# Keys of the last twelve token tiles as columns, in groups of four tiles, in a hybrid attention and convolution block

**Profile.** One profiled execution on the slowest core, in us unless ns is written; L12 is line 12 of the kernel. 1 busy time (PEld: TensorE's weight loads), 2 busy tenths in 40 slices (PEclk: granted clock), 3 DMA queues, 4 the chain that ended last, 5 costly groups with the idle time before them and its releaser, 6 DMA issues.

```text
span 422.2 us, 5426 instructions; the slowest of 8 cores (417.1 to 422.2 us)
## 1 busy us (share of the span) xinstructions
PE 401.1 (95%) x2052; PEld 338.3 (80%) x2052; DVE 271.5 (64%) x449; ACT 202.8 (48%) x307; POOL 82.2 (19%) x117
## 2 busy tenths in 40 slices
PE   1999999999999999999999999999999989997994
PEld 1999987888888888888878888888888778796683
DVE  1887968999977856425351364443378987958352
ACT  3757847626534433433930343332263886875110
POOL 0030203502000000205110040111110367554100
PEclk9999999999999999999999999999999999999999
DMA  7999925455546625821220532222102014185011
GB/s 187 321 282 344 309 102 192 156 186 175 190 149 210 229 65 161 306 73 55 99 100 2 184 116 100 99 99 83 70 0 99 2 49 130 73 271 205 23 50 50
DMA packets 17513, 59.06 MB, mean 140 GB/s; under 512 B 1872, under 2 KB 2512, under 8 KB 17232
## 3 DMA queue, kind: packets, MB, share of 16 engines
q1 hardware_dynamic: 16768, 57.42, 40.0%
q10 hardware_dynamic: 720, 1.30, 1.3%
HBM read 54.52 MB, written 4.19 MB: 139 GB/s over the span
## 4 chain that ended last, share of the span: by engine, by line
PE 77%; DVE 6%; ACT 5%; DMA 5%; issue 5%; POOL 1%; SPq 0%; DVEq 0%; POOLq 0%; ACTq 0%
PE banks L1543 65%; PE banks L1572 4%; PE banks L1616 3%; PE banks L1728 3%; DMA conv_back<-conv_spill 2%; DVE scores L1187 2%; DMA own_all<-own_first 2%; DVE probs L1217 1%; PE banks L1748 1%; DMA late_raw<-w_late 1%; DVE late_lo L1040 1%; ACT conv_out L687 1%; ACT scores L833 1%; ACT probs_t L843 1%; ACT x_hi L656 0%
## 5 line engine op out<-in xcount | busy, mean ns | idle before, releaser
L1543 PE MATMUL banks<-kv_hi,x_hi 128*128 128x512 f32 x256 | 100.9, 394 | 0.0
L1543 PE MATMUL banks<-kv_lo,x_hi 128*128 128x512 f32 x256 | 99.8, 390 | 0.0
L1543 PE MATMUL banks<-kv_hi,x_lo 128*128 128x512 f32 x256 | 99.7, 390 | 0.0
L1543 PEld LDWEIGHTS banks<-kv_lo,x_hi 128*128 128x128 f32 x256 | 48.1, 188 | 10.3
L1543 PEld LDWEIGHTS banks<-kv_hi,x_lo 128*128 128x128 f32 x256 | 48.1, 188 | 9.7
L1543 PEld LDWEIGHTS banks<-kv_hi,x_hi 128*128 128x128 f32 x256 | 48.1, 188 | 9.6
L1040 DVE TENSOR_TENSOR w_lo<-w_raw,w_hi 128x1024 fp32r<-128x1024 f32 x36 | 43.4, 1223 | 15.5 <-ACT w_hi L641 15.4
L1120 DVE SCALAR_TENSOR_TENSOR conv_out<-conv_in,small,conv_out 128x256 f32<-128x256 f32 x120 | 48.8, 475 | 0.0
L706 ACT CAST keys<-banks 64x512 fp32r<-64x512 f32 x32 | 18.6, 582 | 62.5 <-PE banks L1616 62.1
L641 ACT CAST w_hi<-w_raw 128x1024 fp32r<-128x1024 f32 x35 | 36.1, 1047 | 21.9 <-DMA w_raw<-w_early 21.8
L948 POOL TENSOR_SCALAR mean_sq<-ssq 128x1 f32<-128x1 f32 x16 | 9.3, 579 | 185.1 <-ACT rows_late L661 104.3
(11 more groups left out here) (173 smaller groups left out, 709.2 us busy)
## 6 DMA issues: line engine op xcount, KB each, us to landing
w_raw<-w_early SPq DMA_DIRECT2D x35, 512.0 KB, 4.9
x_raw<-x_cols SPq DMA_DIRECT2D x16, 512.0 KB, 3.4
late_raw<-w_late SPq DMA_DIRECT2D x12, 512.0 KB, 4.4
rows_late<-x_rows SPq DMA_DIRECT2D x11, 512.0 KB, 4.9
kv_raw<-w_early SPq DMA_DIRECT2D x8, 512.0 KB, 15.4
rows_early<-x_rows SPq DMA_DIRECT2D x5, 512.0 KB, 4.9
b_raw<-w_early SPq DMA_DIRECT2D x4, 512.0 KB, 16.8
gate_spill<-gate_piece SPq DMA_DIRECT2D x4, 512.0 KB, 5.5
```

The costliest lines, as they stand in the source:

```text
L1543: done = nc.tensor.matmul(out, a, w, start=first and part == 0, stop=last and part == 2)
```

**Old kernel.**

| | before |
|---|---|
| median of 3 runs | 425.97 us (424.89 to 473.18) |
| profiled execution, its own time | 424.0 us |
| its span, slowest core | 422.2 us |
| TensorE matmul busy | 401.1 us (95%) |
| TensorE weight loads busy | 338.3 us (80%) |
| VectorE busy | 271.5 us (64%) |
| ScalarE busy | 202.8 us (48%) |
| VectorE, low half of a weight chunk or token tile | 1223 ns each |
| VectorE, low half of a tile's keys, two operations | 689 ns each |
| transposes of key rows | 64, 9.6 us busy |
| chain that ended last | PE 77%, DVE 6%, ACT 5%, DMA 5%, issue 5% |

**Reference program.**

```python
h = rmsnorm(x, norm_pre_g)                    # x: 2048 tokens x 1024
u_c, z_c, q, k, v, z_a, g = split_cols(h @ w_in)
y_c = conv_branch(u_c, z_c, ...)              # GLU, causal conv of 31 taps, layernorm, swish, projection
# per head (4 heads, 2 maps of 64): scores = q k^T / 8 - slope |t - s|, block-causal mask
# p = softmax(map 0) - lambda * softmax(map 1);  o = rmsnorm(p @ v)
y_a = (o * silu(z_a)) @ w_attn_proj
mixed = sigmoid(g0) * y_c + sigmoid(g1) * y_a
y = x + rmsnorm(mixed @ w_out, norm_post_g)
```

**Change tried.** Tiles 0 to 3 keep their rows and transposes. For tiles 4 to 15, each group of four tiles and each head takes 24 matmuls with the weights stationary and 4 x 128 token columns moving, which give the keys as columns. VectorE multiplies them by the reciprocal norms, spread over all partitions by a store to DRAM and a broadcast load; then they are split from SBUF. Token tiles have six places; three of them lie where the core's own inputs and a place of the weight ring were. The four gate pieces now follow each other without token tiles between them, and the keys of tiles 14 and 15 are made ahead of the seam. Squares of eight tiles' rows are measured early, of the others later.

```diff
+GROUP = 4
+X_SLOTS = 6
+SLOT = {0: 4, 1: 5, 2: 4, 3: 5, 4: 0, 5: 1, 6: 2, 7: 3, 10: 4, 11: 5, 8: 0, 9: 1, 14: 2, 15: 3, 12: 0, 13: 1}
...
+        def turn_rstd(g):
+
+            sp.wait_ge(rstd_ready, GROUP * (g + 1))
...
+            sp.dma_start(dram["rstd_rows"][GROUP * g:GROUP * (g + 1), :].rearrange("t p -> p t"),
+                         rstd[:, GROUP * g:GROUP * (g + 1)], allow_slow_non_contiguous=True).then_inc(rstd_stored, 16)
+            sp.wait_ge(rstd_stored, 16 * g)
+            sp.dma_start(rstd_all[:, :], dram["rstd_rows"][GROUP * g:GROUP * (g + 1), :].rearrange("t p -> (t p)")
+                         .unsqueeze(0).to_broadcast((P, GROUP * P))).then_inc(rstd_loaded, 16)
...
+        def split_columns(g, h):
+
+            n = column_turn(g, h)
+            wait_drained(act, ("kt", g, h))
+            for m in range(MAPS):
+                rows = slice(m * HEAD_DIM, (m + 1) * HEAD_DIM)
+                nc.scalar.copy(keys[rows, h, m, group_columns(g)], k_rows[rows, n % 2, :]).then_inc(kt_hi_ready, 1)
...
+        def scale_columns(g, h):
...
+            nc.vector.tensor_tensor(k_rows[:, n % 2, :], bank(job), rstd_all[:, :], ALU.mult).then_inc(drains(job), 1)
...
+            for k in range(KD):
+                high, low = slots[:, picked, :, 0, k, :], slots[:, picked, :, 1, k, :]
+                for part, (w, x) in enumerate(((kv_hi[0], high), (kv_hi[0], low), (kv_lo[0], high))):
+                    done = nc.tensor.matmul(out.rearrange("p (a b n) -> p a b n", a=2, b=2), w[:, k, cols], x,
+                                            start=k == 0 and part == 0, stop=k == KD - 1 and part == 2)
+            fills(done, ("kt", g, h))
...
         own_rows("g0", GATE0)
-        tokens(2)
         own_rows("g1", GATE1)
         own_rows("g2", GATE2)
+        own_rows("g3", GATE3)
+        tokens(2)
         tokens(3)
-        own_rows("g3", GATE3)
-        tokens(4)
-        tokens(5)
         pe.wait_ge(conv_step, TAPS * CT)
...
-        tokens(6)
+        key_columns(1, 0)
+        key_columns(1, 1)
...
-        tokens(7)
+        key_columns(1, 2)
+        key_columns(1, 3)
         conv_out_rows()
-        for t in range(8, SEAM):
-            tokens(t)
+        for t in range(GROUP, 2 * GROUP):
+            token_rows("v", t)
+        for g in range(2, KEY_GROUPS):
+            for h in range(N_HEADS):
+                key_columns(g, h)
+            for t in range(GROUP * g, min(GROUP * (g + 1), SEAM)):
+                token_rows("v", t)
...
-        token_rows("k", SEAM)
         turn_query(0)
         turn_query(1)
-        token_rows("k", SEAM + 1)
         for s in range(2):
             for piece in pieces(s):
                 score(s, *piece)
-            turn_keys(SEAM + s)
             turn_query(s + 2)
             token_rows("v", SEAM + s)
```

More of the change, by code:

```diff
@@ L49, with before_in_slot, turn_in_slot @@
 RING = 5
-EARLY_ROWS = 5
+EARLY_ROWS = 8
+GROUP = 4
+ROW_TILES = GROUP
+KEY_GROUPS = SEQ // P // GROUP
+X_SLOTS = 6
+SLOT = {0: 4, 1: 5, 2: 4, 3: 5, 4: 0, 5: 1, 6: 2, 7: 3, 10: 4, 11: 5, 8: 0, 9: 1, 14: 2, 15: 3, 12: 0, 13: 1}
+LOAD_ORDER = tuple(SLOT)
+def before_in_slot(t):
+    earlier = [u for u in LOAD_ORDER[:LOAD_ORDER.index(t)] if SLOT[u] == SLOT[t]]
+    return earlier[-1] if earlier else None
+def turn_in_slot(t):
+    return len([u for u in LOAD_ORDER[:LOAD_ORDER.index(t) + 1] if SLOT[u] == SLOT[t]])
 SMALL = CT * (TAPS + 3) + 2
@@ L115, in own, with by_columns, values_of @@
         return [(kind, i) for i in range(OWN)]
+    def by_columns(g, heads=range(N_HEADS)):
+        return [("kt", g, h) for h in heads]
+    def values_of(g):
+        return [("v", t) for t in range(GROUP * g, min(GROUP * (g + 1), SEAM))]
     jobs = [("zc", c) for c in range(CT)] + tokens(0) + own("q")
[L118 to L123, removed]
-    for t in range(8, SEAM):
-        jobs += tokens(t)
+    jobs += tokens(1) + own("za") + own("g0") + own("g1") + own("g2") + own("g3")
+    jobs += tokens(2) + tokens(3) + own("conv_t") + by_columns(1, (0, 1)) + own("conv_back") + by_columns(1, (2, 3))
+    jobs += [("yc", i, half) for i in range(OWN) for half in range(2)] + values_of(1)
+    for g in range(2, KEY_GROUPS):
+        jobs += by_columns(g) + values_of(g)
     return jobs
 def last_jobs():
-    jobs = [("k", SEAM), ("q_t", 0), ("q_t", 1), ("k", SEAM + 1)]
+    jobs = [("q_t", 0), ("q_t", 1)]
     for s in range(2):
-        jobs += scores_of(s) + [("k_t", SEAM + s), ("q_t", s + 2), ("v", SEAM + s)]
+        jobs += scores_of(s) + [("q_t", s + 2), ("v", SEAM + s)]
     for s in range(2, STEPS):
@@ L146, in last_jobs @@
     return jobs
-BANKS_OF = {"k": (6, 7), "v": (6, 7), "k_t": (4, 5), "q_t": (4, 5), "s": (0, 2), "p_t": (4, 5),
+BANKS_OF = {"v": (6, 7), "q_t": (4, 5), "s": (0, 2), "p_t": (4, 5),
             "pv": (6, 7), "o_t": (4, 5), "ya": (0, 1), "m_t": (4, 5), "out": (2, 3, 6, 7)}
@@ L184, in stream_at, with ring_slot, ring_before, ring_turn @@
     return STREAM.index(group) * CHUNKS + j
+def ring_slot(n):
+    last = CHUNKS * STREAM.index(CONV_OUT)
+    return n % RING if n < last else (n - last + 2) % (RING - 1)
+def ring_before(n):
+    earlier = [m for m in range(n) if ring_slot(m) == ring_slot(n)]
+    return earlier[-1] if earlier else None
+def ring_turn(n):
+    return len([m for m in range(n + 1) if ring_slot(m) == ring_slot(n)])
 def late_by_vector(chunk):
@@ L273, in program @@
     own_lo = fixed("own_lo", [P, KD, OWN_T], F32R)
-    place[0] = ro + 20 * KB
-    distance_at = ro
-    gate_c = mem.at("gate_c", ro, [P, OWN, D_MODEL])
+    extra_at = ro + 24 * KB
+    rx = extra_at + 8 * KB
+    r1 = rx + 16 * KB
+    x_parts = mem.at("x_parts", ro, [P, X_SLOTS, 2, KD, P], F32R)
+    x_raw = [mem.at(f"x_raw{u}", ro + 8 * KB * u + 4 * KB, [P, KD, P]) for u in range(X_SLOTS)]
+    distance_at = rx
     distance = mem.at("distance", distance_at, [P, SEQ])
-    rows_late = [mem.at(f"rows_late{u}", ro + 8 * KB + 4 * KB * u, [P, D_MODEL]) for u in range(2)]
-    q_parts_at = ro + 8 * KB
+    q_parts_at = rx + 8 * KB
     q_parts = mem.at("q_parts", q_parts_at, [P, 2, MAPS, 2, P], F32R)
[L281 to L287, removed]
+    masks = mem.at("masks", rx + 12 * KB, [P, BANK])
+    q_twice = mem.at("q_twice", rx + 14 * KB, [P, 2, MAPS, 2, HEAD_DIM])
     r0 = r1 + 96 * KB
@@ L327, in program @@
     gate_piece = mem.at("gate_piece", gate_out_at, [P, OWN, BANK])
+    gate_c = mem.at("gate_c", values_at + 8 * KB, [P, OWN, D_MODEL])
+    rows_late = [mem.at(f"rows_late{u}", values_at + 20 * KB + 4 * KB * u, [P, D_MODEL]) for u in range(2)]
+    rstd_all = mem.at("rstd_all", values_at + 30 * KB, [P, GROUP * P])
     place[0] = values_at + 16 * KB
@@ L339, in program @@
     assert place[0] <= r0
-    late_raw_at = [extra_at, extra_at + 4 * KB, rx + 8 * KB, rx + 12 * KB]
+    late_raw_at = [ro + 4 * KB * u for u in range(LATE_SLOTS)]
     late_raw = [mem.at(f"late_raw{u}", at, [P, CHUNK_COLS]) for u, at in enumerate(late_raw_at)]
@@ L354, in program @@
     late_lo = [mem.at(f"late_lo{n}", at + 8 * KB, [P, 2, D_MODEL], F32R) for n, at in enumerate(late_at)]
-    attn_hi = mem.at("attn_hi", rx, [P, OWN, CT, P], F32R)
-    attn_lo = mem.at("attn_lo", rx + 4 * KB, [P, OWN, CT, P], F32R)
+    attn_hi = mem.at("attn_hi", ro + 16 * KB, [P, OWN, CT, P], F32R)
+    attn_lo = mem.at("attn_lo", ro + 20 * KB, [P, OWN, CT, P], F32R)
     mixed_at = [q_parts_at, values_at + 24 * KB]
@@ L399, in program @@
     lam_step, lam_exp = sem("lam_step"), sem("lam_exp")
-    x_loaded = [sem("x_loaded0"), sem("x_loaded1")]
+    x_loaded = [sem(f"x_loaded{u}") for u in range(X_SLOTS)]
+    rstd_stored, rstd_loaded = sem("rstd_stored"), sem("rstd_loaded")
+    kt_hi_ready, kt_lo_ready = sem("kt_hi_ready"), sem("kt_lo_ready")
     x_hi_ready, x_lo_ready = sem("x_hi_ready"), sem("x_lo_ready")
@@ L447, in wait_used, with x_high, x_low, wait_x @@
             engine.wait_ge(w_used, (CHUNKS - 1) * (n // CHUNKS) + j + 1)
+    def x_high(t):
+        return x_parts[:, SLOT[t], 0, :, :]
+    def x_low(t):
+        return x_parts[:, SLOT[t], 1, :, :]
+    def wait_x(engine, ready, t):
+        engine.wait_ge(ready, LOAD_ORDER.index(t) + 1)
+    def column_turn(g, h):
+        return N_HEADS * (g - 1) + h
+    def group_columns(g):
+        return slice(GROUP * P * g, GROUP * P * (g + 1))
     def own_cols(i):
@@ L478, in load_stream @@
                 if n >= RING:
-                    wait_used(sp, n - RING)
-                sp.dma_start(w_raw[n % RING][:, :], dram["w_early"][CHUNKS * group + j, :, :])\
-                    .then_inc(w_loaded[n % RING], 16)
+                    wait_used(sp, ring_before(n))
+                sp.dma_start(w_raw[ring_slot(n)][:, :], dram["w_early"][CHUNKS * group + j, :, :])\
+                    .then_inc(w_loaded[ring_slot(n)], 16)
         def load_b(j):
@@ L494, in load_x @@
                 sp.wait_ge(lam_step, 2)
+            elif t in (4, 5, 6):
+                wait_filled(sp, ("g3", OWN - 1))
```

(253 more changed lines are left out.)

11 lines of the change are left out of this document (removed).

**Effect.** The kernel now needs 8.9% more time.

The change made the kernel slower: 463.68 us (median of 5 runs, 462.47 to 464.80) against 425.97 us, ratio 1.089, 95% interval 1.086 to 1.092. Ratios here, and the times of the experiments, leave out executions in which the cores of one die ran longer at a lower clock. The lines of a run are of its slowest core (core 3 for the changed kernel) where no other is named.

The account below looks back on a forecast made before the run. TensorE was taken to bound the changed stretch, busy all 50.00 us of its window. 5.4 - 1.5 - 1 = 2.9 us less, from about 425.5 to 422.5 us; 8 times in 10 between 417 and 429 us.

Parts of the forecast that it names:

- the round trips through DRAM and the loads into the six places: Token-tile queue: with the multiplication by the norms, expected hidden behind several microseconds of value tiles; no time charged.
- 48 transposes at 0.45 us a tile: Key transposes of twelve tiles on TensorE: their removal was to save 5.4 us where TensorE is the limit.
- 1.5 us of waits in the four gate projections: Gate pieces without token tiles between: VectorE's low halves arrive about when TensorE asks; 1.5 us allowed.
- 1 us ahead of the first scores: After the query transposes: no key tile covers the query's splitting, 0.37 and 0.43 us; 1 us charged.
- The column matmuls: Key matmuls on TensorE: still 96 for four tiles, 512 columns moving, expected at the same 0.23 us each.
- gates that starve: Last three gates: twelve chunks each late by 0.8 us, 10 us back, 431 us; slower by over 2%: 0.10.

**Why the prediction was wrong.**

**The main cause.** The spread of the reciprocal norms stores four norms of each of 128 partitions to DRAM as 512 pieces of four bytes and reads them back, three times, in the queue that loads the token tiles, and each time the queue waits for the store to land. What stood behind these stores came late. On the slowest core they took 16.9 to 23.3 us to land; the load of tile 13, whose place was free at about 267.5 us, went out at 291.82 us; and TensorE stood still for 23.3 us ahead of the last group's key columns and for 8.2 us at the convolution's turn, where VectorE waited for tile 10. With store and read-back left out, and nothing else, the kernel took 420.13 us in place of 463.68; with the store as 128 pieces of 16 bytes, in the same queue with the same waits, 420.14 and 420.65 us; and three such stores put into the kernel before, ahead of its token loads, took it from 424.87 to 465.27 us.

**The step that failed.** The prediction said that the round trips through DRAM and the loads into the six places have several microseconds of value tiles in front of them and stay hidden. It gave the trip no duration. The kernel before has loads of 512 KB whose medians are 3.4 to 4.9 us, but no store of single elements; presumably the size in bytes, 2 KB, was taken for the size of the job. The runs show it was not the bytes: with nothing else moving on its core, the 512 pieces landed after 19.26 us, and the same bytes as 128 pieces after 2.9 to 6.2 us at the second and third turn of all cores. A price for a piece does not come out: the same 512 pieces took 8.6 to 27.2 us over the cores and turns of the changed kernel. The Trainium skill, DMA: Bandwidth & Descriptors, in "Rules for kernel authors", says that a non-contiguous last dimension lowers to one descriptor for each element; the trace agrees, with 528 packets for the 2 KB (512 and 16 more).

**What also was missed: what stands behind the store.** Tile 13's place was free when tile 9's values were made, before the third store was sent at 272.18 us. The load stood behind it only because the queue sends in program order and waits for the store to land before it reads the norms back. The wait is not all: on four of the eight cores the store landed after 8.6 to 8.9 us, but the load sent then took 18.7 to 19.1 us, and TensorE waited as long as on the others. With the same turns in ScalarE's queue, tile 13's load went out ahead of the third store and the wait for it was 2.7 us, but the kernel still took 441.78 us. Most of that loss is a wait of 12.4 us: beside the first store the last of the loads of tiles 4 to 7 landed 20.66 us after its issue (some 8 us with the turn left out). The Trainium skill, DMA: Bandwidth & Descriptors, "Issuing engines are not separate DMA queues", says that transfers of all issuing engines run on the same 16 DMA engines; that run agrees.

**The terms that held.** Without the turn through DRAM the rest of the change has the ratio 0.9885, which is 4.9 us of 425. The forecast for it was 2.9: 5.4 for 48 transposes at 0.45 us a tile, less 1.5 us of waits in the four gate projections that now follow each other, less 1 us ahead of the first scores. Those two waits were 0.6 and 1.0 us, and the kernel before's 0.4 us ahead of the convolution's projection went: 5.4 - 0.6 - 1.0 + 0.4 = 4.2 us, against 422.2 - 417.7 = 4.5 us of span. The column matmuls start 0.23 us apart, as the row matmuls did. The strongest way to be slower that was named, gates that starve, cost 1.5 us in the changed kernel.

**The rest of the loss.** The changed kernel's span is 45.3 us longer than that without the turn (463.0 - 417.7); the two waits make 31.5. To the start of the third step of scores (353.50 against 314.91 us) the difference is 38.6: 7 us beyond the two waits, which are smaller waits and the half clock after them. The 96 column matmuls behind the long wait, the first of them at half clock, took 24.35 us, where 96 x 0.23 is 22. After that step 6.7 us more are lost on the slowest core (109.5 against 102.8), with its clock low. On the five cores whose clock was 1.00 there, that stretch took 100.5 to 104.1 us. What brings the clock down, long after the waits, is not settled; with the turn left out it was 1.00 to 410 us.

**What to carry to other kernels.**

Look at the pieces that a transfer falls into, not at its bytes, and give every new trip through DRAM a duration before calling it hidden; where the trace of the kernel before has no such transfer, that is the open term of the sum, and the range should carry it. Then ask what stands behind the trip: here the loads sent after such a store came late, also those that had had their place free for long, whether the queue was held by the wait or the load itself was slow. The same 2 KB cut into 128 pieces of 16 bytes cost nothing that could be seen.

**What the runs showed of the hardware that was not expected.**

The DMA engines are idle while such a store is pending. This is the DMA view of the changed kernel from 272 to 291.4 us, 40 slices:

```profile
DMA  0050000000000000000000000000000000000000
GB/s 0 0 4 0 0 0 0 0 0 0 0 0 0 0 0 0 0 0 0 0 0 0 0 0 0 0 0 0 0 0 0 0 0 0 0 0 0 0 0 0
DMA packets 528, 0.00 MB, mean 0 GB/s; under 512 B 528, under 2 KB 528, under 8 KB 528
```

All 528 packets lie in one slice of 0.5 us, some 1 us after the issue; the store is told as landed 18 us later. A DMA share of 0.00 was no sign that nothing was under way. Nor was the landing a sign that it was over: on core 0 the store landed at 281.70 us, and these are its DMA rows from 270 to 300 us, in slices of 0.75 us:

```profile
DMA  0000020000000000000042014505324921998933
GB/s 0 0 0 0 0 2 0 0 0 0 0 0 0 0 0 0 0 0 0 0 16 11 3 5 14 11 3 8 5 3 8 33 5 8 74 109 147 240 142 158
```

The loads sent at 281.70 and 282.07 us moved at mostly 3 to 16 GB/s until about 295 us, some 22 us after the store's packets. It is not the reading back of what was just written: with three such stores in the kernel before, where nothing is read back, core 1's first store landed after 8.31 us and the load of rows behind it 15.12 us after its issue (7.25 on core 2, where the store took 17.92). Where the time goes, no run shows.

The clock of cores 2 and 3 was granted at 0.81, between its two levels, near the end. Windows of the changed kernel on core 3, columns as above; the first holds both 0.50 and 0.81:

```profile
430.00:435.00 5.00, 5.00 (x16) 3.98 (x15) 0.69 (x1) 1.18 (x3) 0.00 (x0) 0.62 0.02 3
435.00:440.00 5.00, 5.00 (x20) 4.15 (x19) 2.19 (x4) 0.00 (x0) 0.00 (x0) 0.81 0.00 0
```

Its matmuls of 512 columns start 0.26 us apart in the second, 0.23 at the full clock; core 0 was granted 1.00 in the same two windows.
